# Bundling the scatters, selector transposes and gathers of an expert group into one segment inside the next gate products

## The diff under test

The four scatters of the last group, the transposes of the hidden rows, the transposed selectors and all four gathers of the next group now stand in one segment amid the gate products at every even q. Within a segment each gather has a bank of its own, and each scatter has one; one semaphore counts them all, and ScalarE and VectorE take them in the new order. The conditional second pass stands behind the last up products.

```diff
+        BETWEEN = [(l, what, g, i) for l in range(DEPTH) for n in range(GROUPS)
+                   for what, g, count in (("scatter", n - 1, 4 if n else 0), ("selectors", n, 1),
+                                          ("gather", n + 1, 4 if n + 1 < GROUPS else 0))
+                   for i in range(count)]
+
+        def made_between(l, what, g, i=0):
+
+            return 1 + BETWEEN.index((l, what, g, i))
+
+        def copied_between(l, what, g, i=0):
+
+            return 1 + [b for b in BETWEEN if b[1] != "scatter"].index((l, what, g, i))
 
...
+        SELECTOR_BANK = 4
+        GATHER_BANK = (1, 6, 7, 5)
+        SCATTER_BANK = (6, 7, 3, 5)
...
+                    hidden_turned(q)
                     if half == 0:
-                        k = PIECES[f"selT{l}{g}"]
-                        piece_in(act, k)
-                        copy(two(scat), pbank(k)[:, 0:SEQ]).then_inc(evac[k % 2], 1)
+                        act.wait_ge(between_ps, made_between(l, "selectors", g))
+                        copy(two(scat), bank[SELECTOR_BANK][:, 0:SEQ]).then_inc(between_sb, 1)
+                        if g + 1 < GROUPS:
+                            for j in range(4):
+                                gathered(g + 1, j)
+                    silu_of(q + 1)
                     if q == DUOS - 2:
                         second_pass(l, flag)
-                    if half == 0 and g + 1 < GROUPS:
-                        gathered(g + 1, 0)
-                        gathered(g + 1, 1)
-                    hidden_turned(q)
-                    silu_of(q + 1)
-                    if half == 0 and g + 1 < GROUPS:
-                        gathered(g + 1, 2)
-                        gathered(g + 1, 3)
-                    if q == DUOS - 2:
                         hidden_turned(q + 1)
                     rows_out(q)
                 act.wait_ge(y_half, l + 1)
...
                 def gather(g, j):
-                    k = f"gather{l}{g}{j}"
                     if j == 0:
                         pe.wait_ge(sel_set, (GROUPS - 1) * l + g)
-                    piece_free(pe, k)
+                    if g >= 2 and GATHER_BANK[j] in SCATTER_BANK:
+                        pe.wait_ge(scatter_read, scatter_added(l, g - 2, SCATTER_BANK.index(GATHER_BANK[j])))
                     for i in range(2):
                         for t in range(TILES):
                             at = i * SEQ + t * P
                             rows, chosen = nrm[:, t, 2 * j + i, :], sel[:, g % 2, t]
-                            last = flip(pbank(k)[:, at:at + P], rows, chosen)
-                    last.then_inc(piece_ready, 1)
+                            last = flip(bank[GATHER_BANK[j]][:, at:at + P], rows, chosen)
+                    last.then_inc(between_ps, 1)
 
                 def turned_selectors(g):
-                    k = f"selT{l}{g}"
                     pe.wait_ge(gated_set, GROUPS * l + g + 1)
-                    piece_free(pe, k)
                     for t in range(TILES):
-                        last = flip(pbank(k)[:, t * P:(t + 1) * P], sel[:, g % 2, t])
-                    last.then_inc(piece_ready, 1)
+                        last = flip(bank[SELECTOR_BANK][:, t * P:(t + 1) * P], sel[:, g % 2, t])
+                    last.then_inc(between_ps, 1)
 
                 def scatter(g, i):
                     t, f = divmod(i, 2)
                     if i == 0:
                         pe.wait_ge(y_act, of_duo(l, 2 * g + 2))
                         pe.wait_ge(y_dve, of_duo(l, 2 * g + 2))
-                        piece_out(pe, f"selT{l}{g}")
-                    if i < 3:
-                        k = f"scatter{l}{g}{i}"
-                        piece_free(pe, k)
-                        b, ready = pbank(k), piece_ready
-                    else:
-                        if g:
-                            pe.wait_ge(fourth_read, (GROUPS - 1) * l + g)
-                        else:
-                            pe.wait_ge(pos_read, l + 1)
-                        b, ready = bank[5], fourth_ps
-                    nc.tensor.matmul(b[:, :], scat[:, t, :], ysb[:, t, f * 512:(f + 1) * 512], start=True,
-                                     stop=True).then_inc(ready, 1)
+                        pe.wait_ge(between_sb, copied_between(l, "selectors", g))
+                        pe.wait_ge(between_sb, copied_between(l, "gather", g + 1, 3))
+                    nc.tensor.matmul(bank[SCATTER_BANK[i]][:, :], scat[:, t, :], ysb[:, t, f * 512:(f + 1) * 512], start=True,
+                                     stop=True).then_inc(between_ps, 1)
 
...
+                def between_halves(q):
+
+                    g, half = divmod(q, 2)
+                    if half == 0 and g:
+                        for i in range(4):
+                            scatter(g - 1, i)
+                    hidden_flips(q)
+                    if half == 0:
+                        turned_selectors(g)
+                        if g + 1 < GROUPS:
+                            for j in range(4):
+                                gather(g + 1, j)
...
                             if m == EARLY:
                                 pe.wait_ge(early_rest, 16 * (l + 1))
                             if flipped is not None:
-                                hidden_flips(flipped)
+                                between_halves(flipped)
                         for i in range(2):
                             last = mm(b[SLOTS * i:SLOTS * (i + 1), :], x[:, c, SLOTS * i:SLOTS * (i + 1)],
                                       matrix(l, m + i).rearrange("p (c n) -> p c n", c=CH)[:, c, :], c == 0, c == CH - 1)
...
                     if l or q:
                         pe.wait_ge(y_act, of_duo(l, q))
                         pe.wait_ge(y_dve, of_duo(l, q))
+                    if q % 2 == 0:
+                        pe.wait_ge(between_sb, copied_between(l, "selectors", q // 2))
+                        if q:
+                            pe.wait_ge(scatter_read, scatter_added(l, q // 2 - 1, SCATTER_BANK.index(3)))
                     for c in range(FC):
                         if c == FC // 2:
                             if flipped is not None:
...
                     if q == DUOS // 2:
                         pe.wait_ge(ovf_set, l + 1)
                         flag = pe.value_load(ovf[0:1, l:l + 1], min_val=0, max_val=1)
-                    if closes_group(q):
-                        for i in range(4):
-                            scatter(g - 1, i)
-                    if half == 0:
-                        turned_selectors(g)
-                        if q == DUOS - 2:
-                            second_pass(l, flag)
-                        if g + 1 < GROUPS:
-                            gather(g + 1, 0)
-                            gather(g + 1, 1)
-                    elif g + 1 < GROUPS:
-                        for j in (2, 3):
-                            piece_out(pe, f"gather{l}{g + 1}{j}")
+                    if half and g + 1 < GROUPS:
+                        pe.wait_ge(between_sb, copied_between(l, "gather", g + 1, 3))
                     pe.wait_ge(silu_sb, x + 1)
                     products("gate", q + 1, flipped=q)
-                    if half == 0 and g + 1 < GROUPS:
-                        gather(g + 1, 2)
-                        gather(g + 1, 3)
                     if q < DUOS - 2:
                         down_products(q)
-                        pe.wait_ge(hid_sb, x + 1)
-                        products("up", q + 1)
-                    else:
-                        pe.wait_ge(hid_sb, x + 1)
-                        products("up", q + 1)
+                    pe.wait_ge(hid_sb, x + 1)
+                    if half == 0 and g + 1 < GROUPS:
+                        pe.wait_ge(between_sb, copied_between(l, "gather", g + 1, GATHER_BANK.index(1)))
+                    products("up", q + 1)
+                    if q == DUOS - 2:
+                        second_pass(l, flag)
                         down_products(q, flipped=q + 1)
...
                 t, f = divmod(i, 2)
                 r = h[:, t, f * 512:(f + 1) * 512]
-                if i < 3:
-                    k = PIECES[f"scatter{l}{g}{i}"]
-                    piece_in(dve, k)
-                    v.tensor_tensor(r, pbank(k)[:, :], r, ALU.add).then_inc(evac[k % 2], 1)
-                else:
-                    dve.wait_ge(fourth_ps, (GROUPS - 1) * l + g + 1)
-                    v.tensor_tensor(r, bank[5][:, :], r, ALU.add).then_inc(fourth_read, 1)
+                dve.wait_ge(between_ps, made_between(l, "scatter", g, i))
+                v.tensor_tensor(r, bank[SCATTER_BANK[i]][:, :], r, ALU.add).then_inc(scatter_read, 1)
 
...
                         hidden(q)
                     if half and g + 2 < GROUPS:
                         selectors_of(g + 2)
-                    if closes_group(q):
+                    if half == 0 and g:
                         for i in range(4):
```

(39 more changed lines are left out.)

## What the kernel has to compute

```python
h = h + hier_moe(rms_norm(h, ln_ffn[layer]), ...)

def hier_moe(h, w_grp, b_grp, w_exp, b_exp, w_gate, w_up, w_down):
    ...
    grp = jnp.argmax(g_logits, axis=-1)
    ...
    top_v, top_i = lax.top_k(e_sel, MOE_TOP_K)
    top_w = jax.nn.softmax(top_v, axis=-1)
    within = jnp.sum(jax.nn.one_hot(top_i, MOE_EPG, dtype=jnp.float32) * top_w[..., None], axis=1)
    gate = jax.nn.one_hot(grp, MOE_GROUPS, dtype=jnp.float32)[:, :, None] * (g_gate * within)[:, None, :]
    y = jnp.zeros((t.shape[0], d), jnp.float32)
    for gi in range(MOE_GROUPS):
        hid = jax.nn.silu(jnp.einsum('td,edf->tef', t, w_gate[gi])) * jnp.einsum('td,edf->tef', t, w_up[gi])
        hid = hid * gate[:, gi, :, None]
        y = y + jnp.einsum('tef,efd->td', hid, w_down[gi])
    return y.reshape(bsz, s, d).astype(h.dtype)
```

## Where the time went without the edit

| | |
|---|---|
| time, median of 3 runs | 954.49 us (953.19 to 955.85) |
| span of the profiled execution | 953.2 us; the profile gives no other time for it |
| TensorE matmul busy | 932.4 us, 98% |
| VectorE, ScalarE busy | 398.0 us (42%), 200.7 us (21%) |
| granted TensorE clock, mean | 0.997 of full speed |
| chain that ended last | TensorE 86%, DMA 10%, VectorE 2% |
| DMA, mean over the span | 296 GB/s |
| DMA in eight slices of 24 us from 214 us | 383 415 427 427 428 427 415 382 GB/s |
| DMA in eight slices of 24 us from 762 us | 410 423 427 428 426 425 414 173 GB/s |

### Its profile

The page is one execution under the profiler, slowest core; times in us unless marked ns, Lnnn a source line. Parts: engine busy times, 40 slices in busy tenths (PEclk is TensorE's granted clock), DMA queues, the critical chain, the costliest instruction groups (busy, mean ns, idle before and its releaser), DMA issues.

```text
span 953.2 us, 12424 instructions
## 1 busy us (share of the span) xinstructions
PE 932.4 (98%) x4962; PEld 582.5 (61%) x4962; DVE 398.0 (42%) x810; ACT 200.7 (21%) x406; POOL 20.4 (2%) x42
## 2 busy tenths in 40 slices
PE   9999999999999999999999999999999999999996
PEld 5578745763333333288999999999576533333332
DVE  4325543361121212166665666665544512112124
ACT  3000721343121121121011011100124331212102
POOL 0210000000000000000000000000000000000000
PEclk9999999999999999999999999999999999999998
DMA  9994229569999999999786557652875899999994
GB/s 340 319 347 153 89 92 408 219 272 383 415 427 427 428 427 415 382 284 261 172 213 151 140 142 192 167 187 105 352 286 221 314 410 423 427 428 426 425 414 173
DMA packets 119751, 282.54 MB, mean 296 GB/s; under 512 B 5126, under 2 KB 83286, under 8 KB 108696
## 3 DMA queue, kind: packets, MB, share of 16 engines
q1 hardware_dynamic: 118256, 278.18, 79.1%
q0 software_dynamic: 1168, 3.40, 1.1%
q10 hardware_dynamic: 280, 0.31, 0.1%
HBM read 280.76 MB, written 1.11 MB: 296 GB/s over the span
## 4 chain that ended last, share of the span: by engine, by line
PE 86%; DMA 10%; DVE 2%; issue 1%; ACT 0%; SPq 0%; POOL 0%; DVEq 0%; POOLq 0%; ACTq 0%
PE banks L1452 80%; DMA ring<-expert_w_up_in 7%; PE banks L1455 4%; PE banks L1954 2%; DMA ring<-expert_w_down_in 2%; DMA ring<-xkv_w_in 1%; DVE scratch L2836 0%; DVE nrm L2549 0%; SPq L743 0%; DVE mx L2553 0%; DVE h L2327 0%; DVE nrm L2469 0%; ACT nrm L1142 0%; DVE scratch L2593 0%; DVE nrm L2418 0%
## 5 line engine op out<-in xcount | busy, mean ns | idle before, releaser
L1452 PE MATMUL banks<-ring,scratch 128*64 128x512 f32 (+2 forms) x1656 | 405.1, 567 | 6.4 <-DMA ring<-expert_w_up_in 4.5
L1452 PEld LDWEIGHTS banks<-ring,scratch 128*64 128x64 f32 (+1 forms) x1656 | 152.0, 146 | 202.9 <-issue 201.1
L1452 PE MATMUL banks<-late,ring 128*128 128x256 f32 (+1 forms) x704 | 119.9, 330 | 0.4 <-ACT late L883 0.4
L1452 PE MATMUL banks<-scratch 128*128 128x128 f32 (+5 forms) x508 | 117.5, 397 | 1.8 <-DVE scratch L2836 1.5
L1452 PEld LDWEIGHTS banks<-late,ring 128*128 128x128 f32 x704 | 107.5, 191 | 10.9 <-issue 1.5
L2830 DVE TENSOR_SCALAR scratch<-banks 32x1024 f32<-32x1024 f32 x28 | 34.2, 1222 | 190.8 <-PE banks L1452 190.6
L1079 ACT ACTIVATE scratch<-banks 128x512 f32<-128x512 f32 (+4 forms) x84 | 57.7, 701 | 266.0 <-PE banks L1455 179.3
L1452 PEld LDWEIGHTS banks<-scratch 128*128 128x128 f32 (+2 forms) x508 | 63.9, 174 | 48.8 <-issue 42.3
L1452 PE MATMUL banks<-ring,late 128*128 128x512 f32 (+3 forms) x296 | 88.2, 446 | 0.0
L1452 PE MATMUL banks<-scratch,ring 128*128 128x128 f32 (+1 forms) x464 | 68.3, 304 | 0.3 <-DMA ring<-xkv_w_in 0.3
L1452 PEld LDWEIGHTS banks<-scratch,ring 128*128 128x128 f32 x464 | 62.7, 191 | 5.3 <-DMA ring<-xkv_w_in 1.2
(11 more groups left out here) (217 smaller groups left out, 683.8 us busy)
## 6 DMA issues: line engine op xcount, KB each, us to landing
ring<-expert_w_gate_in SPq DMA_DIRECT2D x22, 2048.0 KB, 15.5
ring<-expert_w_down_in SPq DMA_DIRECT2D x18, 2048.0 KB, 14.1
ring<-odd_w_in_in SPq DMA_DIRECT2D x72, 512.0 KB, 6.3
ring<-expert_w_up_in SPq DMA_DIRECT2D x16, 2048.0 KB, 16.9
ring<-expert_w_down_in SPq DMA_DIRECT2D x40, 512.0 KB, 10.1
ring<-expert_w_up_in SPq DMA_DIRECT2D x32, 512.0 KB, 10.5
scratch<-expert_w_gate_in SPq DMA_DIRECT2D x4, 2048.0 KB, 11.3
ring<-expert_w_gate_in SPq DMA_DIRECT2D x16, 512.0 KB, 8.0
```

What stands on the lines that cost most here:

```text
L1452: return giving_back(nc.tensor.matmul(dst, lhsT, rhs, start=start, stop=stop))
```

## Timing with the edit

Change in run time: +2.4%.

The changed kernel takes 977.44 us (977.15 to 977.82, four runs) against 955.0 us (953.19 to 955.85, four runs): a ratio of 1.0239, 95% interval 1.0222 to 1.0257. It is slower by 22.4 us.

The account below looks back on a forecast made before the run. TensorE was taken to bound the expert loops; seven fewer interruptions per layer at 0.30 us make 4.2 us, of which weight waits leave 1.4 us off 954.49 us: 953.1 us predicted, range 950.3 to 955.3 us.

Parts of the forecast that it names:

- its place costs a branch either way: Conditional second pass (overflow pass): not taken, so wherever it stands it costs only a branch.
- The price of an interruption: Expert loops: each piece of full-width work between half-width matmuls costs TensorE about 0.30 us beyond its work.
- nothing on VectorE is waited for in the loops: Expert loops, where the change acts: TensorE's matmuls run almost without a gap and wait for neither ScalarE nor VectorE.
- seven interruptions: Expert loop of each layer: seven fewer switches to full-width work, 2.1 us a layer, 4.2 us in both.
- the gain would meet the weights: Expert loops: DMA at its 427 GB/s plateau, so savings ahead of the last up-matrix wait become longer waiting.
- 1.4 us of the 4.2 us: Both expert loops: of 4.2 us saved, 0.5 us remains in the first layer and 0.9 us in the second.
- the last wait for weights to stay where it was: Each layer's expert loop: four of seven removed interruptions lie ahead of the last up-matrix wait, three behind it.
- three interruptions' gain: Behind each layer's last up-matrix wait: 0.9 us saved, partly taken back in the first layer by last down matrices.
- the new bank waits would be harmless: Segment and layer end: VectorE's adds take 0.70 us against 0.93 us a scatter; ScalarE has 7 us for copies.
- The rival that the prediction named: Bundled segment waits for gather banks just used as scatter banks: 0.6 us in six groups, 958 us; slower overall 0.06.

## Looking back

### Why the prediction was wrong

**The main cause is a lost release of a ring slot, which has nothing to do with bundling.** The prediction was 953.1 us (950.3 to 955.3 us), and 977.44 us were measured. It said that the conditional second pass (for experts with more tokens than slots) isn't taken, so that its place costs a branch either way. That step failed. Nothing in the pass runs, but the kernel's helpers attach a pending release (an increment of the semaphore that the weight loads wait on) to the next matmul written in the program. With the pass moved directly behind the last up products, that matmul lay inside the branch that isn't taken. The release of the first layer was lost, the ring of six slots worked one release late from then on, and the changed kernel took 977.44 us against 955.0 us. With nothing but the release carried over the conditional, it took 955.17 us against 954.84 us (ratio 1.001, interval 0.9996 to 1.0023). The kernel before, with one release dropped at that place in the first layer and nothing else, took 975.32 us (ratio 1.0198, interval 1.0171 to 1.0225). So the loss of time is there without the bundle, and the bundle is there without the loss of time.

**Why one release cost over 20 us, and only in the second layer.** Between the expert loops the stretch took 341.7 us with and without the loss, although loads there were issued later too (a matrix of the cross-attention at 645.1 us instead of 636.9 us): they have slack. The experts' loads don't. The first down matrix of the second layer's experts was issued at 753.0 us instead of 739.3 us, behind the first duo's gate products instead of ahead of them, and from 738 to 753 us the DMA moved 141 GB/s instead of 265. From 765 to 825 us it then ran at 404 to 430 GB/s, no faster than in the kernel before (409 to 428 GB/s), so the deficit stayed. It even grew: from 825 to 845 us the DMA moved 309 GB/s instead of 428, as an up matrix was issued only at about 837 us, when the gate products had given a slot back. TensorE waited 21.6 us in this loop instead of 2.1 us. Matmuls behind three of the waits ran at a lower granted clock (0.56 of full speed from 774.1 to 780 us), which cost 6.0 us. Less the 3.3 us that the bundle saves there (taken from the kernel with the release kept), this makes 22.2 us of the 24.2 us by which the loop grew. Of the other 2.0 us, 1.4 us can be the price of stretches that begin anew: there are twelve waits for weights in this loop and three with the release kept, and each new start costs about 0.16 us (an estimate from the rows of the kernel before); 0.6 us stay open. 2.4 us of the 21.6 us lie at the very end: the pieces of the last down matrices were issued until 948.8 us, instead of about 924 us, and waited for four times. With the release lost in the second layer only, the kernel took 957.26 us, its loop of the second layer took 194.6 us as with both kept (194.5 us), and there were no such waits; the loads left at that point don't need that release.

The Trainium skill, "Perfetto Trace Analysis", section "Identifying Performance Opportunities", says that a gap which keeps coming back on the engine that should be saturated can mean that there isn't enough SBUF for the next tile. The trace agrees in a roundabout way: SBUF was the same, but one slot of six was never counted as free, and waits of 4.7, 3.7, 1.5, 2.7 and 1.2 us came one behind the other. On the clock, the Trainium skill's page "TensorE: Matmul & The Clock Gate", section "What's actually happening", gives 1.2 GHz for an idle array and 2.4 GHz for a busy one; the trace agrees with 0.56 behind a pause of 4.7 us, and with 1.00 from 780 to 790 us, after 6 us of matmuls. But the pause alone doesn't tell it: behind a wait of 2.71 us 16 matmuls took 5.35 us, behind one of 2.74 us later in the loop the usual 3.65 us.

**The price of an interruption was too low.** The prediction took 0.30 us for every switch between the pairs of 64-column matmuls and full-width work. The trace with the release kept gives 0.53 us in the second group: 6.77 us of full-width work in three places became 6.03 us in one, and two fewer stretches began anew at 0.16 us each. Of this, 0.20 us are no switching but the scatters themselves (3.73 us became 3.53 us), whose weight loads waited for VectorE's adds before, each time up to 0.8 us; the prediction had said that nothing on VectorE is waited for in the loops. Over the second layer's loop 3.3 us were saved, where seven interruptions at 0.30 us made 2.1 us.

**That the gain would meet the weights was right, and too weak.** The prediction left 1.4 us of the 4.2 us that it counted in both loops. With the release kept, the two loops together gained 1.3 us in the profiled execution (1.6 us in the first layer, a loss of 0.3 us in the second), and the times show no difference. It took the last wait for weights to stay where it was, with three interruptions' gain behind it. What it missed is that the scatters and gathers ahead of the gate products had been covering the landing of the gate matrices. Moved amid those products, they left TensorE waiting 8.5 us for gate matrices, which it had never waited for; waits for weights rose from 5.4 to 11.1 us, and the last one in the second layer moved from 830 to 906 us. That the moved work is what had covered the landing is read from the trace, where all four gate waits stand at places that it left; no run moves it alone.

**That the new bank waits would be harmless was right.** Neither with nor without the release does the trace show a wait of TensorE for the copies or adds of the segment in the expert loops. The rival that the prediction named, bundled banks that must be waited for, with 958 us, did not happen.

### What to carry to other kernels

When a block that may not run is moved, look for what the code around it defers to "the next instruction": releases, increments and waits that a helper attaches later must be settled before the branch, or carried over it. A kernel with one release too few goes on running and shows it only where the loads have no slack; so compare the issue times of the loads in both traces, and if each goes when the next one used to go, count the releases. And work that stands between two streams of weights may be hiding a landing: before it is moved, look at what the matmul behind it waits for without it.

### What the runs showed of the hardware

Two waits of 4.7 and 3.7 us stand in the profile as "issue", for nothing that it shows, yet they are waits for weights: they are gone when the release is kept, and they come (4.0 and 3.65 us) when one release is dropped from the kernel before. And a late load can cost twice: the wait itself, and then the matmuls at the lower clock, 16.51 us for 64 that otherwise take 13.90 us. It doesn't always: of twelve waits for weights in that loop three had slower matmuls behind them, those of 4.7, 3.7 and 2.71 us, while behind one of 2.74 us, and behind one of 2.72 us in the kernel with the release kept, 16 matmuls took 3.65 us as ever.
